# Bias table loads moved behind the second projection burst, gate vector stored as 64-byte rows, last output tile finished in parts, 96 of 128 halo tokens moved to the second token half

**Profiler page.** How to read it: one execution, slowest core, us unless ns; L and a number is a source line. 1 busy time by engine, 2 the same in 40 slices (tenths; PEclk the granted TensorE clock), 3 DMA queues, 4 the chain that set the end, 5 groups by cost and what they waited for, 6 DMA issues and landing times.

```text
span 683.8 us, 11342 instructions; the slowest of 8 cores (679.7 to 683.8 us)
## 1 busy us (share of the span) xinstructions
PE 533.2 (78%) x3691; PEld 268.0 (39%) x3746; DVE 486.6 (71%) x741; ACT 307.5 (45%) x683; POOL 53.9 (8%) x95
## 2 busy tenths in 40 slices
PE   0111115289999999999999999999986999999980
PEld 0111112145444448554455545444432444444430
DVE  1000000069999978999999999999998888567773
ACT  1111101136312158636997988999577045012111
POOL 2211112101000100000000000000210000000000
PEclk9999999579999999999999999999997999999995
DMA  8999999999953874338369645377999940355422
GB/s 141 191 189 191 191 187 188 190 244 173 169 96 63 129 119 64 61 62 125 62 103 158 101 82 90 59 121 97 74 169 227 203 130 12 134 163 184 124 88 96
DMA packets 21784, 89.76 MB, mean 131 GB/s; under 512 B 4288, under 2 KB 5472, under 8 KB 14944
## 3 DMA queue, kind: packets, MB, share of 16 engines
q0 software_dynamic: 13712, 76.58, 62.6%
q1 hardware_dynamic: 8016, 12.46, 6.9%
HBM read 139.00 MB, written 8.79 MB: 216 GB/s over the span
## 4 chain that ended last, share of the span: by engine, by line
PE 56%; DMA 20%; issue 8%; ACT 8%; DVE 5%; POOL 0%; DVEq 0%; ACTq 0%; POOLq 0%
PE psf L691 33%; PE psf L872 15%; DMA wb<-wada 14%; DMA wres<-wslabs 3%; DVE vT L1104 2%; DMA wb<-wslabs 2%; PE psf L735 2%; ACT P L959 2%; PE psf L841 1%; PE psf L801 1%; ACT Pb L969 1%; PE psf L789 1%; ACT L959 1%; PE psf L702 1%; ACT PT L976 1%
## 5 line engine op out<-in xcount | busy, mean ns | idle before, releaser
L1104 DVE SCALAR_TENSOR_TENSOR vT<-uT,cpk,vT 128x512 f32<-128x512 f32 (+1 forms) x390 | 316.1, 871 | 4.2 <-ACT vT L935 1.0
L691 PE MATMUL psf<-hT,wb 128*128 128x512 bf16 (+1 forms) x1310 | 259.2, 351 | 4.6 <-DMA wb<-wslabs 1.6
L691 PEld LDWEIGHTS psf<-hT,wb 128*128 128x128 bf16 x1344 | 115.2, 98 | 132.2 <-issue 6.2
L691 PE MATMUL psf<-chl,wb 128*128 128x2 bf16 x768 | 23.4, 164 | 101.3 <-DMA wb<-wada 101.3
L1052 DVE COPY mtmp<-psf 128x2 f32<-128x2 f32 x16 | 2.5, 159 | 121.7 <-PE psf L691 121.7
L889 ACT ACTIVATE hT<-xst,modT,s1T 128x640 bf16<-128x640 f32 (+1 forms) x32 | 26.5, 864 | 113.1 <-DVE s1T L1057 80.9
L691 PEld LDWEIGHTS psf<-chl,wb 128*128 128x128 bf16 x768 | 22.3, 101 | 106.2 <-issue 104.8
L872 PE MATMUL psf<-woutb,yTa 128*128 128x512 bf16 x249 | 59.9, 379 | 1.5 <-DVE sgcT L1165 1.2
L872 PE MATMUL psf<-woutb,sgcT 128*128 128x512 bf16 x251 | 59.7, 379 | 0.3
L959 ACT ACTIVATE P<-psf,nm 128x161 f32<-128x161 f32 x128 | 48.7, 396 | 4.5 <-DVE nm L1112 4.2
L1021 ACT ACTIVATE sq<-vT,nmean 128x2048 bf16<-128x2048 f32 x7 | 14.0, 2000 | 79.2 <-DVE nmean L1200 79.2
(11 more groups left out here) (103 smaller groups left out, 525.5 us busy)
## 6 DMA issues: line engine op xcount, KB each, us to landing
wb<-wada POOLq DMA_DIRECT2D x24, 1024.0 KB, 20.0
wb<-wslabs POOLq DMA_DIRECT2D x19, 1024.0 KB, 10.9
woutb<-wout POOLq DMA_DIRECT2D x16, 512.0 KB, 18.9
vT<-xs SPq DMA_DIRECT2D x7, 1024.0 KB, 7.7
out<-vT POOLq DMA_DIRECT2D x7, 1024.0 KB, 4.6
xst<-xT POOLq DMA_DIRECT2D x8, 640.0 KB, 24.3
xst<-xT POOLq DMA_DIRECT2D x8, 512.0 KB, 29.0
wres<-wslabs POOLq DMA_DIRECT2D x2, 1024.0 KB, 26.4
```

The lines of the kernel that those rows point to most:

```text
L691: ins = e.matmul(out, lhsT=l, rhs=r, start=(i == 0), stop=(i == len(pairs) - 1))
L1104: e.scalar_tensor_tensor(out=acc[:, lo:lo + n], in0=ub[:, 2 + j + lo:2 + j + lo + n], scalar=cpk[:, C_CW + r * 31 + j:C_CW + r * 31 + j + ...
```

**Starting point.**

| | before |
|---|---|
| time, median | 684.93 us |
| profiled execution: its time / span of the slowest core | 685.32 us / 683.8 us |
| spans of the eight cores | 679.7 to 683.8 us |
| PE busy (share of the span) | 533.2 us (78%) |
| DVE busy | 486.6 us (71%) |
| ACT busy | 307.5 us (45%) |
| chain that ended last | PE 56%, DMA 20%, issue 8%, ACT 8%, DVE 5% |
| HBM read, written | 139.00 MB, 8.79 MB |

**Computes.**

```python
mod = (silu(c) @ w_ada + b_ada)                 # (1, 3*2048)
shift, scale, gate = split(mod, 3)
h = x * (1 + scale) + shift                     # 8192 x 2048
q, k, v, g_attn, glu_a, glu_b, g_conv = split(h @ w_in)
y_attn = banded_sink_attention(q, k, v, rel_bias, sinks) * silu(g_attn)   # window 128, T5 bias
y_conv = conformer_conv(glu_a, glu_b, ...) * silu(g_conv)  # GLU, causal conv width 31, LayerNorm, SiLU, pointwise
y = concat([y_attn, y_conv]) @ w_out
out = layer_norm(ALPHA * x + gate * y, ln_g, ln_b)         # mean, then mean of (y - mu)**2
```

**Patch.** Four things are changed, and the order in `stage_order` with them.

1. The scatter of the bias table to DRAM scratch and its sixteen reloads wait for the end of `BURST` (line 558 and those behind it); they ran in the opening before. The identity matrix is loaded later in the GpSimd queue.
2. Columns of `hT` are rolled by 512. The first token part is 32 halo tokens and 512 own ones (544 columns), the second part 512 own tokens and the other 96 halo tokens (608 columns). The key pieces of the halo (`K` with part 2) move from `SECOND` to `THIRD`.
3. The gate columns are permuted on the host so that a partition holds 16 consecutive gate values, and the store to scratch writes 128 rows of 64 bytes where it wrote 2,048 single floats.
4. The two halves of each tile's last step become rows of their own (`FP`). The last tile is not stored as one: its sum and squares are taken over columns 0 to 1023, 1024 to 1535 and 1536 to 2047 separately (the squares about the mean of the first half, with a correction added ahead of the root), and it goes out in three transfers over the SyncE queue.

```diff
-SECOND = [("Gs", 0), ("Ga", 1, 0), ("Gb", 1, 0), ("Gs", 1), ("K", 0, 0, 0), ("K", 0, 1, 0), ("K", 0, 0, 2), ("K", 0, 1, 2)]
+SECOND = [("Gs", 0), ("Ga", 1, 0), ("Gb", 1, 0), ("Gs", 1), ("K", 0, 0, 0), ("K", 0, 1, 0)]
 BURST = [("Ga", 0, 1), ("Gb", 0, 1), ("Ga", 1, 1), ("Gb", 1, 1)]
-THIRD = [("K", 0, 0, 1), ("K", 0, 1, 1)]
-BANKS = dict(zip(FIRST + SECOND + BURST + THIRD, (0, 1, 6, 2, 3, 6, 4, 5, 6, 4, 0, 1, 2, 3, 4, 5)))
+THIRD = [("K", 0, 0, 2), ("K", 0, 0, 1), ("K", 0, 1, 1), ("K", 0, 1, 2)]
+BANKS = dict(zip(FIRST + SECOND + BURST + THIRD, (0, 1, 6, 2, 3, 6, 4, 5, 0, 1, 2, 3, 6, 4, 5, 6)))
...
+LAST_DVE = [("NA",), ("EC", 0), ("NB",), ("NE",), ("EC", 1), ("ND",), ("LA",), ("LB",), ("LC",), ("LD",), ("LE",)]
+LAST_ACT = [("SA",), ("SB",), ("SC",), ("RT",)]
+LAST = {row[0] for row in LAST_DVE + LAST_ACT}
...
-            return [("pe", units[-1])] if n == 0 else [("PW", 7 if n in (1, 4) else 15)] + ([("FO", n - 4)] if n > 4 else [])
+            return [("pe", units[-1])] if n == 0 else [("PW", 7 if n in (1, 4) else 15)] + ([("FP", 2 * n - 7)] if n > 4 else [])
         if k == "EM":
             return [("WO", n), ("bc",)] + ([("EA", n // 2 - 2)] if n >= 4 else [])
         if k == "EA":
             return [("EM", 2 * n), ("EM", 2 * n + 1), ("xt", n // 2)]
         if k == "NMN":
-            return [("EA", 2 * n + 1)] + ([("FO", n - 2)] if n >= 2 else [])
+            return [("EA", 2 * n + 1)] + ([("FP", 2 * n - 3)] if n >= 2 else [])
         if k == "SQ":
-            return [("NMN", n), ("Z", 15)] + ([("FO", n - 2)] if n >= 2 else [])
+            return [("NMN", n), ("Z", 15)] + ([("FP", 2 * n - 3)] if n >= 2 else [])
         if k == "FO":
             return [("SQ", n), ("bc2",), ("TM", 15)]
+        if k == "FP":
+            return [("FO", n // 2)]
+        if k in LAST:
+            return {"NA": [("EA", 14)], "EC": [("EM", 30 + n), ("EA", 14), ("xt", 7)], "NB": [("EC", 0)], "NE": [("SB",)],
+                    "ND": [("EC", 1)], "SA": [("NA",), ("SQ", 6)], "SB": [("EC", 0)], "SC": [("EC", 1)],
+                    "RT": [("SC",), ("ND",)], "LA": [("SA",), ("FP", 13)], "LB": [("RT",)], "LC": [("SC",)], "LD": [],
+                    "LE": []}[k]
...
-             [("SD", 0), ("SD", 1)], [("Z", n) for n in range(16)], [("SQ", n) for n in range(8)]],
+             [("SD", 0), ("SD", 1)], [("Z", n) for n in range(16)], [("SQ", n) for n in range(7)] + LAST_ACT],
         dve=[glu_rows, [("mred", n) for n in range(8)]] +
             [[(k, i) for i in range(32)] for k in ("MX", "RD", "Y")] +
-            [[(k, 0), (k, 1)] for k in ("VA", "VB")] + [[(k, n) for n in range(16)] for k in ("TS", "TM", "W", "EA")] +
-            [[("EM", n) for n in range(32)]] + [[(k, n) for n in range(8)] for k in ("NMN", "FO")],
+            [[(k, 0), (k, 1)] for k in ("VA", "VB")] + [[(k, n) for n in range(16)] for k in ("TS", "TM", "W")] +
+            [[("EA", n) for n in range(15)], [("EM", n) for n in range(32)], [("NMN", n) for n in range(7)],
+             [x for n in range(7) for x in (("FO", n), ("FP", 2 * n), ("FP", 2 * n + 1))], LAST_DVE],
...
-    xst = [sb("xst%d" % i, [128, 2, TG0], F32, o_sgc + i * 2 * TG0 * 4) for i in range(NXS)]
+    xst = [sb("xst%d" % i, [128, 2, XW], F32, o_sgc + i * 2 * XW * 4) for i in range(NXS)]
...
+    def col(token):
+        return (token + HALO + 512) % TT
+
     def pieces(u):
-        return (HALO - 32, 32, 0) if u[0] == "Gs" else (HALO + u[2] * 512, 512, 32 + u[2] * 512)
+        return (col(-32), 32, 0) if u[0] == "Gs" else (col(u[2] * 512), 512, 32 + u[2] * 512)
...
             e.wait_ge(s_ebv, 1)
+            e.wait_ge(s_unit, unit[BURST[-1]] + 1)
             e.dma_start(out=bass.AP(bsc_d, 0, [[QB * LB, 16], [LB, QB], [1, LB]]),
                         in_=bass.AP(Eb, 0, [[LB, 16], [0, QB], [1, LB]])).then_inc(d_bs, 16)
...
             e.wait_ge(s_gate, 1)
-            e.dma_start(out=bass.AP(gsc_d, 0, [[1, 128], [128, 16]]), in_=gateT[:, :],
-                        allow_slow_non_contiguous=True).then_inc(d_gs, 16)
+            e.dma_start(out=bass.AP(gsc_d, 0, [[16, 128], [1, 16]]), in_=gateT[:, :]).then_inc(d_gs, 16)
...
+            for n, lo, w in ((3, 0, 1024), (5, 1024, 512), (6, 1536, 512)):
+                e.wait_ge(s_lout, n)
+                e.dma_start(out=out_d.ap()[7 * 128:8 * 128, lo:lo + w], in_=tile_at(7, lo, w)).then_inc(d_last, 16)
             for i in range(4):
-                e.wait_ge(d_out[i], 32)
+                e.wait_ge(d_out[i], 16 if i == 3 else 32)
+            e.wait_ge(d_last, 48)
...
-            e.dma_start(out=identb[:, :], in_=id_d.ap()).then_inc(d_id, 16)
...
                 tg, p = n // 8, n % 8
-                lo, w = (0, TG0) if tg == 0 else (TG0, 512)
+                lo, w = (col(-32), 544) if tg == 0 else (col(512), XW)
...
+            e.dma_start(out=identb[:, :], in_=id_d.ap()).then_inc(d_id, 16)
...
-            for t8 in range(8):
+            for t8 in range(7):
...
-                        group(psf[:, bk:bk + 32], [(w[:, kc, 0:128], hT[:, kc, HALO - 32:HALO]) for kc in range(KC)])
-                        group(psf[:, bk + 32:bk + 64], [(w[:, kc, 128:256], hT[:, kc, HALO - 32:HALO])
+                        group(psf[:, bk:bk + 32], [(w[:, kc, 0:128], hT[:, kc, col(-32):col(-32) + 32]) for kc in range(KC)])
...
             def make_h(kc, tg):
                 n = 8 * tg + kc // 2
-                lo, w = (0, TG0) if tg == 0 else (TG0, 512)
+                lo, w = (col(-32), 544) if tg == 0 else (col(512), XW)
...
+                elif kind in ("SA", "SB", "SC"):
+                    k = ("SA", "SB", "SC").index(kind)
+                    lo, w = ((0, 1024), (1024, 512), (1536, 512))[k]
+                    e.wait_ge(s_lstat, 1)
+                    e.wait_ge(s_ea, 15 + k)
+                    e.wait_ge(s_sq, 7)
+                    e.activation(out=rows(sq4, lo, w), in_=tile_at(7, lo, w), func=AF.Square, bias=l_negc[:, :],
+                                 accum_out=l_sq[:, k:k + 1]).then_inc(s_lsq, 1)
+                elif kind == "RT":
+                    e.wait_ge(s_lsq, 3)
+                    e.wait_ge(s_lstat, 9)
+                    e.activation(out=l_sd[:, :], in_=l_sq[:, 2:3], func=AF.Sqrt, scale=1.0 / D, bias=l_bias[:, :]
+                                 ).then_inc(s_lrt, 1)
...
                 if j == 12:
-                    e.wait_ge(d_bias, 256)
                     e.tensor_copy(out=A(bias, KW, [[KS, 4]]), in_=cpk[:, C_SK:C_SK + 4]).then_inc(s_b32, 1)
...
+                elif kind == "FP":
+                    t8, hf = row[1] // 2, row[1] % 2
+                    i2, lo = t8 % 2, hf * 1024
                     e.wait_ge(s_og, 4 * t8 + 2)
-                    for hf in range(2):
-                        lo = hf * 1024
-                        e.scalar_tensor_tensor(out=tile_at(t8, lo, 1024), in0=tile_at(t8, lo, 1024),
-                                               scalar=sd[:, i2:i2 + 1], in1=rows(lnb_bc, lo, 1024), op0=ALU.mult,
-                                               op1=ALU.add).then_inc(s_og, 1)
+                    e.scalar_tensor_tensor(out=tile_at(t8, lo, 1024), in0=tile_at(t8, lo, 1024),
+                                           scalar=sd[:, i2:i2 + 1], in1=rows(lnb_bc, lo, 1024), op0=ALU.mult,
+                                           op1=ALU.add).then_inc(s_og, 1)
+                elif kind == "NA":
+                    e.wait_ge(s_ea, 15)
+                    e.tensor_scalar(out=l_negc[:, :], in0=rsum[:, 1, 0:1], scalar1=-1.0 / 1024.0, scalar2=None,
+                                    op0=ALU.mult).then_inc(s_lstat, 1)
+                elif kind == "EC":
+                    k = row[1]
+                    lo = 1024 + k * 512
+                    e.wait_ge(s_em, 31 + k)
+                    e.scalar_tensor_tensor(out=tile_at(7, lo, 512), in0=tile_at(7, lo, 512), scalar=float(ALPHA),
+                                           in1=rows(tg_sb[1], k * 512, 512), op0=ALU.mult, op1=ALU.add,
+                                           accum_out=l_sum[:, k:k + 1]).then_inc(s_ea, 1)
+                elif kind == "NB":
+                    e.wait_ge(s_ea, 16)
+                    e.tensor_tensor(out=l_r[:, :], in0=rsum[:, 1, 0:1], in1=l_sum[:, 0:1], op=ALU.add).then_inc(s_lstat, 1)
+                    e.wait_ge(s_lstat, 2)
+                    e.scalar_tensor_tensor(out=l_h[:, :], in0=l_negc[:, :], scalar=float(D), in1=l_r[:, :], op0=ALU.mult,
+                                           op1=ALU.add).then_inc(s_lstat, 1)
+                elif kind == "NE":
+                    e.wait_ge(s_lsq, 2)
+                    e.scalar_tensor_tensor(out=l_e[:, :], in0=l_sq[:, 0:1], scalar=l_sq[:, 1:2], in1=pinv[:, :], op0=ALU.add,
+                                           op1=ALU.mult).then_inc(s_lstat, 1)
+                    e.wait_ge(s_lstat, 4)
+                    e.tensor_scalar(out=l_ep[:, :], in0=l_e[:, :], scalar1=EPS, scalar2=None, op0=ALU.add
```

(72 more changed lines are left out.)

**After the run.** New time over old: 1.0091, so slower.

The changed kernel took 691.88 us (median, 691.13 to 692.64), against 685.2 us for the kernel before in the same rounds: ratio 1.0091, interval 1.0074 to 1.0109. It is slower by 0.9%. The spans of the cores went from 679.7 to 683.8 us to 684.3 to 690.6 us.

What follows compares the result with a forecast made beforehand. The prediction took the opening as bound by the DMA engines and the tail as a serial chain for the last tile. Gains of 4.5 + 4 = 8.5 us gave 676.4 us, range 673 to 680.5.

Steps and rivals of the forecast that it cites:

- The opening ends about 4.5 us earlier: Opening: 96 of 640 columns out of eight loads saves 2.5 us, bias traffic leaving saves about 2 us.
- The bias traffic is booked as 2 us of gain in the opening: Opening: its queue takes 5.0 us of the engines, bias packets perhaps half, so about 2 us come back.
- The token columns moved to the second part cost nothing: Second token part: hT pieces were some 8 us ahead of the burst, so the moved bytes should cost nothing.
- Everything behind the opening shifts with it: After the opening: everything should shift by 4.5 us, as TensorE is busy throughout.
- The strongest way to the other side: Middle: bias loads and wider second part starve burst and slabs, order opens gaps; 687 us; chance of slower 0.03.
- The gate store lies beside the path: 0: Gate store to scratch: claimed to be off the path, so changing it gains 0.
- The tail gives 4 us: Last tile's serial chain: working and storing by parts, less the added small operations, saves 4 us together.
- The halved pieces: Last tile: piece behind the last matmul falls from 1.23 to about 0.65 us, squares from 2.00 to about 0.7.
- the small operations: Last tile: six or seven small operations take about 0.7 us of the gain back.
- The store: Last tile: most has left early, a quarter megabyte remains where a megabyte took 4.6 us; worth another 2.5 us.

**Why the prediction was wrong.**

The main cause of the measured 0.9% is one wait. The traffic of the attention bias table (a scatter to DRAM scratch and sixteen reloads) was moved behind the burst, the 64 matmuls over the second token part, while the first instruction that reads it kept its place in ScalarE's queue, ahead of the copies of the first query products. ScalarE stood 27.4 us at it, the query products held their PSUM banks, and TensorE stood 12.4 to 15.5 us (median 14.2) and, on the slowest core, ran its next 4 us at a granted clock of 0.50. The same move alone, on the kernel before, made it 1.84% slower with the same gap (13.0 to 15.6 us). The changed kernel with only that one read put later in ScalarE's queue, and the table as late as in the whole change, had no gap, and a ratio of 0.9799 (0.9759 to 0.984) where the whole change had 1.0091. The two ratios are from different chips; the traces say the same, with 359.2 us from the first streamed slab to the output projection where the whole change had 372.3 and the kernel before 357.3 (medians of the cores). The Trainium skill's page "TensorE: Matmul & The Clock Gate", section "Architectural detail: the array is 16× 32×32, not 1× 128×128", says that ScalarE's queue is strictly first in, first out; the trace agrees, with four ready query copies behind the 27.4 us.

Point by point:

- **The opening ends about 4.5 us earlier** (2.5 from 96 fewer columns, 2 from the bias traffic). The sum was right: TensorE started on the resident slabs 4.4 us earlier, median of the cores. The split is less sure. On another chip the changed kernel's opening ended at 141.7 us with the bias traffic put back into it and at 139.4 and 140.1 in two runs with it behind the burst, so 1.6 to 2.3 us for the bias. There the kernel before with late bias traffic, and so with the 96 columns still in, ended it at 140.8, which leaves the columns 0.7 to 1.4 us, while the cores of one run differ by up to 4.6. The 2.5 us used 309 GB/s, read in a slice behind the end of the opening; within it the slices from 6 us on moved 148 to 213 GB/s.
- **The bias traffic is booked as 2 us of gain in the opening, and its later arrival at nothing.** This is the step that failed. I asked what the moved traffic would hold up, and not who reads what it brings. The ScalarE timeline of before has the first bias copy at 181.17 us, right behind the last key copy at 180.48, and the table could not be there by then. The trace of before had all the numbers: its burst ended at 173.5 us, 169 with the gain of the opening; the scatter had taken 28.1 us beside the ada slabs and the issue of the reloads 8.8, so the table lands at 206 or later, while the four query pieces end at 180.3 - 4.5 + 13.8, near 190. That is a gap of 16 us. The slowest core of the changed kernel showed 24.3 us for the scatter, 10.3 for the issue of the reloads and 1.9 for the last of them (the last two overlap a little), and the eight cores a gap of 12.4 to 15.5 us.
- **The token columns moved to the second part cost nothing, as its hT pieces are some 8 us ahead of the burst.** Right: the burst ran without a stop (13.83 us for 64 matmuls, 13.76 before), and TensorE waited at most 1.2 us for a streamed slab.
- **Everything behind the opening shifts with it.** Wrong for the reason of the bias table: the output projection started 11.6 us later and not 4.5 earlier.
- **The strongest way to the other side: starved burst and slabs, gaps in the middle, 687 us.** The side was right, the mechanism was not. With the bias traffic late and only its first reader moved, TensorE's longest wait for a streamed slab was 2.0 us on any core, so the late traffic as such starves nobody.
- **The gate store lies beside the path: 0.** Almost right for the first chip, where two cores of the kernel before wait for output weights, 0.2 and 1.6 us. Wrong as a rule: on another chip the gate store alone gave 0.9974 (0.9958 to 0.999), through the loads of output weights that the 2,048 single floats had held up.
- **The tail gives 4 us.** Right in kind and too small: 6.0 us, 19.5 to 13.5 on the median core. The halved pieces came as forecast (0.69 and 0.72 us). VectorE's work behind the last matmul shrank by 1.4 us (10.84 to 9.45), as the forecast had it (2.2 less 0.7 for the small operations). The store was the term too small: from VectorE's last instruction to the span's end it fell by 4.7 us (8.31 to 3.65) where 2.5 had been forecast. How much of that is the earlier start and how much the smaller last part was not separated.

So 4.4 and 6.0 us were gained, where 8.5 had been forecast, 0.5 was lost between the end of the opening and the first streamed slab, and 15.5 were lost from there to the output projection: together 5.6 us more, where the median span of the cores rose by 5.3. The slowest core, which sets the time, rose by more, as the wait differs by up to 3 us from core to core (12.6 us on the core with a span of 684.3, 15.3 on that with 690.6).

What stays open is why the changed kernel with its bias traffic back in the opening gained 12 us on its chip, where the terms of the first chip add to about 8 (6.0 of the tail and about 2 of the columns). The gate store is the likely rest. The one trace of that chip with the old store, of the kernel before with the bias traffic late, has TensorE waiting 1.9 to 7.0 us for output weights and 131.3 us in the output projection (median of the cores); the three traces there with the new store have no such wait and 125.0 us. That is up to 6.3 us, but the kernel before was not traced there, so it is not shown.

**What to carry to other kernels.**

Before a load is moved later, find the first instruction that reads it in each engine's queue, add up the new time of arrival from landings in the trace under the load of that stretch, and compare; a reader that waits holds up all that stands behind it, needed or not. If the load is to be late, the reader has to be moved with it, and where a model in the program lays down the order, the load's time of arrival has to be in the model. A transfer's bandwidth can be free while its latency is not: here the late traffic held no slab up by more than 2.0 us, and its reader stood for 27.4.

**What the runs showed of the hardware.**

- A scatter of 512 rows of 768 bytes from SyncE's queue took 23.1 to 25.2 us on the eight cores beside slab loads of 1 MB from GpSimd's queue, and 5.7 to 6.1 us when it started 20 us and more later, with the engines otherwise nearly idle. The Trainium skill's page "DMA: Bandwidth & Descriptors", section "Queues, rings and completion order", says that each DMA engine takes turns between the queues it has work for, packet by packet. No run here shows the turns themselves; the traces show that the small transfer took four times as long.
- 8 KB written as 2,048 single floats took 20.7 to 39.0 us to land where 128 rows of 64 bytes took 9.6 to 13.7, and in the kernel before TensorE waited up to 4.9 us for output weights loaded over another queue, a wait that was gone on every core with this store alone changed.
- After an idle stretch of 15.3 us TensorE had a granted clock of 0.50 for the next 4 us and 0.92 for 4 more, 2.3 us on top of the wait. After one of 4.9 us eight matmuls took 3.62 us instead of 1.89, at a granted clock of 0.50. The idle time alone understates what a wait costs.
